# RWKV inverses: a level's transposed inverse made by a turn and a whole copy, in place of a second product and a masked copy

**Profile.** The page is one execution under the profiler, slowest core; times in us unless marked ns, Lnnn a source line. Parts: engine busy times, 40 slices in busy tenths (PEclk is TensorE's granted clock), DMA queues, the critical chain, the costliest instruction groups (busy, mean ns, idle before and its releaser), DMA issues.

```text
span 3047.9 us, 38547 instructions
## 1 busy us (share of the span) xinstructions
PE 2772.6 (91%) x16084; PEld 2176.5 (71%) x16084; DVE 1763.5 (58%) x2719; ACT 1125.5 (37%) x1749; POOL 77.0 (3%) x142
## 2 busy tenths in 40 slices
PE   5999998998889887979999999996989999999995
PEld 3787776777667763567777888875467888888883
DVE  3214236798788871644565555653255776767775
ACT  5213223455556551334455465542122222222122
POOL 0000001000000000000000000000000000000000
PEclk9999998999999998989999999997998999999997
DMA  5232223322110204111001001112111111111111
GB/s 231 76 118 90 84 98 119 136 87 87 42 35 1 77 1 165 42 49 42 23 28 42 35 29 35 36 35 94 45 49 42 42 56 49 48 56 42 42 35 55
DMA packets 52156, 190.38 MB, mean 62 GB/s; under 512 B 5776, under 2 KB 6160, under 8 KB 51984
## 3 DMA queue, kind: packets, MB, share of 16 engines
q1 hardware_dynamic: 44640, 161.18, 15.2%
q0 software_dynamic: 7344, 26.74, 2.1%
HBM read 156.96 MB, written 30.93 MB: 62 GB/s over the span
## 4 chain that ended last, share of the span: by engine, by line
PE 80%; DVE 11%; ACT 3%; issue 2%; DMA 1%; POOL 0%; POOLq 0%; SPq 0%; DVEq 0%; ACTq 0%
PE bank L430 78%; DVE z L1424 1%; DVE states_hi L2462 1%; PE bank L2184 1%; PE bank L1203 1%; DMA w<-w_ada 1%; DVE z L1415 1%; DVE rows L2462 1%; DVE w_r L2361 0%; ACT z L1604 0%; PE bank L1053 0%; ACT z L1606 0%; DVE z L1430 0%; ACT z L1602 0%; DVE h_high L1740 0%
## 5 line engine op out<-in xcount | busy, mean ns | idle before, releaser
L430 PE MATMUL bank<-X_r,wp 128*128 128x512 f32 x1408 | 434.5, 390 | 0.0
L430 PEld LDWEIGHTS bank<-X_r,wp 128*128 128x128 f32 x1408 | 265.1, 188 | 55.4
L430 PE MATMUL bank<-hT_low,wp 128*128 128x512 f32 x704 | 275.1, 391 | 0.2 <-DVE hT_low L2804 0.2
L430 PE MATMUL bank<-h_low_r,wh 128*128 128x512 f32 x640 | 255.2, 399 | 8.7 <-DVE w_r L2361 5.8
L430 PE MATMUL bank<-wd,fa 128*128 128x512 f32 x1056 | 250.3, 397 | 10.1 <-issue 9.0
L430 PE MATMUL bank<-h_high_r,w_r 128*128 128x512 f32 x640 | 251.6, 393 | 0.0
L430 PE MATMUL bank<-h_high_r,wh 128*128 128x512 f32 x640 | 251.5, 393 | 0.0
L430 PEld LDWEIGHTS bank<-wd,fa 128*128 128x128 f32 x1056 | 199.1, 189 | 59.5 <-issue 9.4
L1738 DVE TENSOR_TENSOR prod<-bank,rows 128x512 f32<-128x512 f32 x208 | 142.1, 683 | 135.7 <-PE bank L430 135.7
L430 PE MATMUL bank<-h_low,w 128*128 128x512 f32 x528 | 210.6, 399 | 4.4 <-DVE w_r L1252 4.4
L430 PE MATMUL bank<-h_high,w_r 128*128 128x512 f32 x528 | 208.2, 394 | 0.0
(11 more groups left out here) (429 smaller groups left out, 5193.0 us busy)
## 6 DMA issues: line engine op xcount, KB each, us to landing
w<-w_ada SPq DMA_DIRECT2D x60, 512.0 KB, 4.8
w<-w_up SPq DMA_DIRECT2D x44, 512.0 KB, 3.8
w<-w_hg SPq DMA_DIRECT2D x40, 512.0 KB, 3.3
w<-w_in SPq DMA_DIRECT2D x33, 512.0 KB, 3.4
ahead_kept<-ahead POOLq DMA_DIRECT2D x29, 512.0 KB, 3.5
w<-w_down SPq DMA_DIRECT2D x22, 512.0 KB, 3.3
raw<-ahead_kept SPq DMA_DIRECT2D x9, 512.0 KB, 3.7
mixT<-mix_kept SPq DMA_DIRECT2D x8, 512.0 KB, 7.0
```

Of the source, the lines that this page charges most:

```text
L430: return t.e.matmul(o, lhsT, rhs, start=start, stop=stop, skip_group_check=True)
```

**Old kernel.**

- time, median of 3: 3045.56 us (3044.84 to 3059.4)
- profiled execution, its own time: 3050.03 us
- its span in the profile: 3047.9 us
- TensorE (PE) busy: 2772.6 us, 91%
- VectorE (DVE) busy: 1763.5 us, 58%
- ScalarE (ACT) busy: 1125.5 us, 37%
- GpSimd (POOL) busy: 77.0 us, 3%
- mean granted TensorE clock: 0.956 of full

**Task.**

```python
def step(state, inp):                       # per head, S = 1024 tokens, N = 64
    r_t, w_t, k_t, v_t, kk_t, b_t = inp     # b = kk * a
    sa = jnp.einsum('bhij,bhj->bhi', state, -kk_t)
    state = (state * w_t[:, :, None, :]
             + sa[..., None] * b_t[:, :, None, :]
             + v_t[..., None] * k_t[:, :, None, :])
    y_t = jnp.einsum('bhij,bhj->bhi', state, r_t)
    return state, y_t
```

**Modification.** In each level up to 32, the product whose result went into `ttb` is gone, with its masked copy. In its place a new step `lvt` transposes the new `tb` on TensorE, and ScalarE copies the whole result into `ttb`. It stands in the order behind the next level's `lvl`. The next `lvl2` or `lvl3` waits for it. The prices and lanes by which the order is computed are changed with it.

```diff
                     for n in LEVELS:
                         for h in range(2):
                             yield ("lvl", ht, hf, n, h)
+                            if n > 2:
+                                yield ("lvt", ht, hf, n // 2, h)
                         for h in range(2):
                             yield ("lvl2", ht, hf, n, h)
 ...
                     for h in range(2):
                         yield ("lvl", ht, hf, 64, h)
+                        yield ("lvt", ht, hf, 32, h)
 ...
-                  "lvl2": 2, "lvl3": 1, "c1": 1, ...
+                  "lvl2": 1, "lvt": 1, "lvl3": 1, "c1": 1, ...
 ...
-                "lvl": lambda: (head, [("PE", 1.1), ("ACT", 0.6)]),
-                "lvl2": lambda: (head, [("PE", 2.1), ("DVE", 1.5)]),
-                "lvl3": lambda: (head + [slot], [("PE", 0.9), ("DVE", 0.8)]),
+                "lvl": lambda: ([("see", ("lt", h)), ("see", ("tb", h)), ("ub", h)], [("PE", 1.1), ("ACT", 0.6)]),
+                "lvl2": lambda: ([("see", ("ub", h)), ("see", ("ttb", h)), ("tb", h)], [("PE", 1.1), ("DVE", 0.75)]),
+                "lvt": lambda: ([("see", ("tb", h)), ("ttb", h)], [("PE", 0.5), ("ACT", 0.6)]),
+                "lvl3": lambda: ([("see", ("ub", h)), ("ttb", h), slot], [("PE", 1.1), ("DVE", 0.8)]),
 ...
                     t.wait_ge(*r_out1("lvl", ht, hf, m, h))
-                    if kind == "lvl2":
-                        t.wait_ge(*R.free(n))
-                        for c in range(4):
-                            i = mm(t, R.ap(n)[:, tile_cols(c)], ttb[(2 * ht + hf) % 2][h][:, tile_cols(c)], ub[h][:, tile_cols(c)], True, True)
-                        i.then_inc(R.fill(n), 1)
-                        n += 1
+                    if m > 2:
+                        t.wait_ge(*r_out1("lvt", ht, hf, m // 2, h))
                     t.wait_ge(*R.free(n))
+                    whole, change = ttb[(2 * ht + hf) % 2][h], ub[h]
+                    left, right = (whole, change) if kind == "lvl2" else (change, whole)
                     for c in range(4):
-                        i = mm(t, R.ap(n)[:, tile_cols(c)], ub[h][:, tile_cols(c)], ttb[(2 * ht + hf) % 2][h][:, tile_cols(c)], True, True)
+                        i = mm(t, R.ap(n)[:, tile_cols(c)], left[:, tile_cols(c)], right[:, tile_cols(c)], True, True)
                     i.then_inc(R.fill(n), 1)
+                elif kind == "lvt":
+                    t.wait_ge(*r_out1("lvl2", *step[1:]))
+                    turns(n, tb[step[4]], 0)
 ...
-                    if kind == "lvl2":
-                        v.wait_ge(*R.full(n))
-                        v.e.copy_predicated(quad(tb[h]), rep(M[f"low{m}"]), quad(R.ap(n))).then_inc(R.empty(n), 1)
-                        n += 1
+                    dst, mask = (tb[h], f"low{m}") if kind == "lvl2" else (ttb[(2 * ht + hf) % 2][h], "up64")
                     v.wait_ge(*R.full(n))
-                    v.e.copy_predicated(quad(ttb[(2 * ht + hf) % 2][h]), rep(M[f"up{m}"]), quad(R.ap(n))).then_inc(R.empty(n), 1)
+                    v.e.copy_predicated(quad(dst), rep(M[mask]), quad(R.ap(n))).then_inc(R.empty(n), 1)
 ...
                     a.wait_ge(*R.full(n))
                     a.e.activation(ub[h], R.ap(n), ACT.Copy).then_inc(R.empty(n), 1)
+                elif kind == "lvt":
+                    ht, hf, m, h = step[1:]
+                    a.wait_ge(*R.full(n))
+                    a.e.activation(ttb[(2 * ht + hf) % 2][h], R.ap(n), ACT.Copy).then_inc(R.empty(n), 1)
```

More of the change, by code:

```diff
@@ L843, in build @@
         BANKS1 = {"part": 1, "lora": 1, "ksum": 2, "rsum": 2, "vtok": 1, "ktok": 1, "btok": 1, "inv": 2, "lvl": 1,
-                  "lvl2": 2, "lvl3": 1, "c1": 1, "c2": 1, "c3": 2, "ysum": 2, "yrs": 2, "s2": 1, "svtok": 1, "osum": 2, "mod": 1,
+                  "lvl2": 1, "lvt": 1, "lvl3": 1, "c1": 1, "c2": 1, "c3": 2, "ysum": 2, "yrs": 2, "s2": 1, "svtok": 1, "osum": 2, "mod": 1,
                   "modt": 1}
@@ L876, in model1, with takes @@
                 }[kind]()
-            head = [("head", step[-1])]
-            heads = [("head", 0), ("head", 1)]
+            h = step[-1]
+            def takes(*names):
+                return [(n, h) for n in names for h in range(2)]
             slot = ("slot", (2 * step[1] + step[2]) % 2) if kind in ("inv", "lvl3", "c1", "c2", "c3") else None
@@ L893, in model1 @@
                 "btok": lambda: (["c"], [("PE", 0.5), ("ACT", 0.5)]),
-                "inv": lambda: ((heads if step[3] == 1 else heads + [slot] if step[3] == 0 else [("see", slot)]),
+                "inv": lambda: ((takes("lt", "ttb") + [slot] if step[3] == 0 else takes("tb") if step[3] == 1 else [("see", slot)]),
                                 [("PE", 1.0), ("DVE", 3.0 if step[3] == 0 else 1.5)]),
-                "lvl": lambda: (head, [("PE", 1.1), ("ACT", 0.6)]),
-                "lvl2": lambda: (head, [("PE", 2.1), ("DVE", 1.5)]),
-                "lvl3": lambda: (head + [slot], [("PE", 0.9), ("DVE", 0.8)]),
+                "lvl": lambda: ([("see", ("lt", h)), ("see", ("tb", h)), ("ub", h)], [("PE", 1.1), ("ACT", 0.6)]),
+                "lvl2": lambda: ([("see", ("ub", h)), ("see", ("ttb", h)), ("tb", h)], [("PE", 1.1), ("DVE", 0.75)]),
+                "lvt": lambda: ([("see", ("tb", h)), ("ttb", h)], [("PE", 0.5), ("ACT", 0.6)]),
+                "lvl3": lambda: ([("see", ("ub", h)), ("ttb", h), slot], [("PE", 1.1), ("DVE", 0.8)]),
                 "c0": lambda: (["c"], [("DVE", 0.1)]),
@@ L1111, in mixers_tensor @@
                         t.wait_ge(*r_out1("lvl2", ht, hf, m // 2, h))
-                        t.wait_ge(*r_out1("lvl2", ht, hf, m // 2, h, j=1))
                     t.wait_ge(*R.free(n))
@@ L1572, in mixers_scalar @@
                     if m > 2:
-                        a.wait_ge(*r_full("lvl2", ht, hf, m // 2, h, j=1))
+                        a.wait_ge(*r_full("lvl2", ht, hf, m // 2, h))
                     elif ht or hf:
@@ L1662, in mixers_pool @@
                             g.wait_ge(*r_full("lvl", *before, 64, h))
+                            g.wait_ge(*r_full("lvt", *before, 32, h))
                         g.e.tensor_copy(quad(tb[h]), rep(C["ident"])).then_inc(ident_set, 1)
```

**Predicted.** TensorE's row of work was taken to bound the mixer stage, VectorE close behind. TensorE's 32 us counted, the other effects nearly even: about 30 us, all reaching the end, giving 3015 us, range 2994 to 3038.

**After the run.**

| | before | after |
|---|---|---|
| time, median of 4 | 3045.27 us (3044.84 to 3059.4) | 3021.07 us (3020.46 to 3025.36) |
| ratio | | 0.99, 95% interval 0.988 to 0.992 |
| profiled execution, its own time | 3050.03 us | 3020.46 us |
| its span | 3047.9 us | 3018.3 us |
| TensorE busy | 2772.6 us | 2734.8 us |

The medians differ by 24.2 us. The kernel before was timed again with the experiments: 3050.68 us (19 executions) beside the first four of them, 3049.5 us (14 executions) beside the last two. The kernel after was not, so its gain lies between 24 and 30 us.

A forecast was written before the change was run, and what follows sets the result against it.

The forecast's parts named there:

- What is removed and added: Mixer stage: off TensorE 80 products (88.6 us), off VectorE 80 masked copies (57.7 us); added 80 turns, 80 ScalarE copies (47.4 us).
- The price of a turn: TensorE, mixer stage: four tiles take 0.66 us as a turn, 1.06 as a product; 80 x 0.40 = 32 us saved.
- The step that failed: Mixer stage: TensorE's 32 us all reach the end; gains from VectorE's relief nearly even with ScalarE's 47 us and new order.
- VectorE's relief: Mixer stage: 58 us off VectorE (545 to about 488) should bring stick-breaking steps that share it sooner.
- TensorE's busy share, 89%: Mixer stage, 466 to 1136 us: TensorE works 597.8 of 670 us, so its row of work bounds the stage.
- TensorE's idle time, of which some was to go: Mixer stage: some of TensorE's 72 idle us should go, with no size given.
- The rival named: Level's second product waits 0.66 + 0.59 us in most of 80 cases, 100 us, two thirds filled; 3048 us; slower: 0.06.
- The new order: Order of all steps, computed anew: counted with ScalarE's 47 us against VectorE's relief, without a size of its own.
- a level's shorter chain: Each level: one product and one masked copy where two and two stood; no size of its own.

**Why the prediction came out nearly right.**

The prediction was 3015 us (2994 to 3038) and faster at 0.75; the time is 3021.07 us. Direction and size held, the size partly by luck. The main cause of the 24 us is that the change takes work off two engines that both limit the mixer stage: 32 us off TensorE and 49 us off VectorE. Giving TensorE its work back alone, in the same order, took the kernel to 3044.15 us. Giving VectorE 80 spare masked copies, 60 us of work that nothing waits for, took it to 3051.9 us. The kernel before took 3050.68 and 3049.5 us beside these two runs.

Below, "the end of the mixers" is the first product of the last head pair's output sums on TensorE, in one profiled execution of each kernel. The change brought it 27.0 us forward, from 1139.5 to 1112.5 us.

- **What is removed and added.** Forecast: 32 us off TensorE, 58 off VectorE, 47 on ScalarE. Up to the end of the mixers TensorE's busy time fell by 32.4 us, VectorE's by 49.3, and ScalarE's rose by 45.7. The masked copies on VectorE that went lasted 57.6 us in sum (69.1 to 11.5), as forecast; the busy time fell by less, since such copies overlap their neighbours. The row that was read for the removed product, `bank<-ub,ttb`, is that of the product that stays. The one that went is `bank<-ttb,ub`, whose matmuls fell from 105.1 to 18.1 us; the size, 87.0 us against 88.6, is nearly the same, so the sum did not suffer. The price of a turn (0.40 us less than a product for four tiles, read from another transpose of the same shape) was right: from start to start a product of four tiles took 0.89 us and a turn 0.48. "TensorE: Matmul & The Clock Gate" of the Trainium skill, Part 4 (PE-mode transpose), tells of a full 128x128 transpose in one matmul whose result goes to PSUM, at about 275 ns in a kernel's context (for bf16). The trace agrees, with float32 operands, 273 ns in the median:

```profile
L1060 PE MATMUL bank<-fc,tb x320: 272/273/476, 477.0 to 1081.6; 128*128 128x128 f32 x160
```

- **The step that failed: that all of TensorE's 32 us reach the end, and that VectorE's relief is nearly even with ScalarE's load and the new order.** TensorE's relief is worth less than its size: with the turn made as a full product again, TensorE had 27.9 us more to do and the end of the mixers came 17.7 us later, since 10 us of the work went into idle time. VectorE's relief is worth more than ScalarE's load costs: the spare masked copies on VectorE cost 29.7 us, spare copies on ScalarE (51 us in sum) 15.2 us. So TensorE's relief was given too much and VectorE's, against ScalarE's load, too little, and the two errors nearly cancelled. The three measured prices, 17.7 + 29.7 - 15.2 = 32 us, are near the 27.0 us of the change. Scaled to the change's own busy times they (32.4 of 27.9, 49.3 of 51.2, 45.7 of 37.1) they are an estimate of 20.6 + 28.6 - 18.7 = 30.5 us.
- **TensorE's busy share, 89%, was read as "TensorE bounds".** With two engines at 89% and 81%, a third at 51%, and one fixed order on each, the stage has no single bound. TensorE's idle time, of which some was to go, rose from 72.7 to 78.2 us. Each engine's work was paid at a part of its size, and VectorE's hardly below TensorE's:

| added to the kernel after | busy time of the instructions concerned | busy time of the engine | end of the mixers | by medians |
|---|---|---|---|---|
| turns made as full products (TensorE) | +36.7 us | +27.9 us | +17.7 us | +18 to 23 us |
| 80 spare masked copies (VectorE) | +60.0 us | +51.2 us | +29.7 us | +27 to 31 us |
| 80 spare copies (ScalarE) | +50.7 us | +37.1 us | +15.2 us | +10 to 14 us |

- **ScalarE was the right place for the copy.** With the copy of the turn moved to VectorE and TensorE's order kept, the kernel took 3056.26 us, and the end of the mixers came 36.4 us later. The copy itself is longer there (678 ns against 593), and TensorE waited 19.9 us for it ahead of the next product, against 7.8 us for ScalarE's. "ScalarE: Activation LUTs" of the Trainium skill (Step-by-step: what each stage is for) says that "ScalarE is closer to PSUM, VectorE is closer to SBUF", and draws from it where ScalarE should write. The two durations, of the same tile read out of PSUM and written to SBUF, agree with the sentence in sign; they don't test what the difference comes from.
- **The rival named, a second product that waits for turn and copy (3048 us), did not come.** The kernel after waits 7.8 us for it in all, in 4 waits. The turn and its copy run beside the next level's first products: in the last half's level 32 the first head's turn starts at 1072.04 us, its copy ends at 1073.77, and TensorE, never idle between, comes to the second product at 1073.91.
- **The new order was named, but without a number of its own.** The kernel before, with only new lanes and one price in the model that computes the order, took 3078.53 us, 0.81% more than before, with the same work. That is another order than the kernel after's. What the kernel after's order costs or gives stays open. With the turn as a full product and its copy on VectorE, so with about the old work in the kernel after's order on TensorE, the end of the mixers is 48.8 us behind that of the kernel after and 21.8 us behind that of the kernel before. But there TensorE waits 12.5 us for VectorE's copy, where the kernel after waits 7.8 us for ScalarE's, and VectorE's work stands on the path to `ttb`, so these 21.8 us are not the price of the order alone. The sum of the three prices above leaves only 3 to 5 us for it, no more than single executions differ by. The old order can't hold the new steps, so it was not tried with them. Nor was it tried what a level's shorter chain, by itself, gives.

**What to carry to other kernels.**

In a stage where several engines are above half busy and each follows a fixed order, price a change by all engines that it relieves or loads, each at a part of its work, and measure that part by adding work that nobody waits for. Take the size of the work in one measure for all engines: the time of the added instructions is more than what they add to the busy time (60.0 against 51.2 us here). Where a change also makes a scheduler compute a new order, give the order a term of its own, about as wide as a run with only the scheduler's inputs changed shows it: here 22 to 28 us, as large as the gain.

**What the runs showed of the hardware that was not expected.**

With more pauses on TensorE went a lower granted clock, and that is part of the price of VectorE's work. With the spare masked copies on VectorE the stage had the same matmuls as the kernel after, but TensorE stood idle 21.0 us more, its granted clock in the stage was 0.93 in place of 0.95, and the matmuls' busy time rose from 568.4 to 577.1 us. So 8.7 of the 29.7 us are the same matmuls, slower. Over all eight kernels, in the stage up to the end of the mixers, the granted clock falls as TensorE's idle time rises:

| TensorE idle | granted clock | kernels |
|---|---|---|
| 67.9 us | 0.96 | the turn as a full product |
| 72.7 and 78.2 us | 0.95 | the kernel before, the kernel after |
| 83.6 to 87.1 us | 0.94 | turn as a product with its copy on VectorE; the new lanes alone; spare copies on ScalarE |
| 99.1 and 105.6 us | 0.93 | spare copies on VectorE; the copy of the turn on VectorE |

That the pauses lower the clock is argued from this and not shown by itself. The clock also differs between executions of one kernel: over the whole span it was 0.959 in the profiled execution of the kernel after and 0.955 to 0.957 in its three others, so the 8.7 us may be somewhat too large.
